# Moving the build of a bias table from SyncE's queue early in layer 0 to GpSimd's queue late in layer 0

### Which function is being tuned?

```python
for layer in range(DEPTH):
    mod_lat = jnp.split(silu(c) @ ada_w[layer] + ada_b[layer], 6)       # and mod_ctx from c_ctx
    h = modulate(x, pre_mix_g[layer], mod_lat[0], mod_lat[1])
    p = h @ (even_w_in if layer == 0 else odd_w_in)
    a, b = (mla(p), swa(p)) if layer == 0 else (na(p, na_rpb), gqa(p))
    x = x + mod_lat[2] * rms_norm(concat(a, b) @ w_out, post_mix_g[layer])
    h = modulate(x, pre_ffn_g[layer], mod_lat[3], mod_lat[4])
    x = x + mod_lat[5] * rms_norm(conv_ffn(h), post_ffn_g[layer])
# in na(): the only reader of na_rpb [8 heads, 15, 31]
bias = rpb[:, dr_idx[None, :, None], dc_idx[:, None, :]]                # one value per pair of a query and a key
s_loc = q @ k.T * scale + bias
```

### What was edited?

The zeroing, the load, the scaling and the store of the table all go to GpSimd's program and queue, in one piece, right after the store of modulation row 19 of layer 1 and ahead of those of rows 20 to 23. The semaphore `tz_ready` is gone; GpSimd waits for its own steps and for the load. The sizes, the values and the one wait of the reader (`tz_out` in layer 1) stay.

```diff
@@ sync, ahead of the input projection of layer 0
             x_moves("norm0", range(2, NT))
-            sp.wait_ge(tz_ready, 1)
-            sp.dma_start(rpb[:, 48:48 + 31], I["na_rpb"][0].rearrange("h r c -> (h r) c")).then_inc(tz_in, 16)
@@ sync, after the head loads of SWA, ahead of norm1's
                 head_loads(names[1], ATT[layer][1], (names[0], ATT[layer][0]))
-                if layer == 0:
-                    sp.wait_ge(tz_ready, 2)
-                    sp.dma_start(toeplitz[:, :].rearrange("r (c x) -> r c x", x=TZ_W),
-                                 rpb[:, 0:TZ_W].unsqueeze(1).to_broadcast([8 * 15, GRID_W, TZ_W])).then_inc(tz_out, 16)
@@ gpsimd
-            Q.memset(rpb[:, :], 0.0).then_inc(tz_ready, 1)
             pool.wait_ge(o_lo, 1)
             norm("norm0")
-            pool.wait_ge(tz_in, 16)
-            Q.tensor_scalar(rpb[:, :], rpb[:, :], 1.0 / NA.scale, 1.0, ALU.mult, ALU.mult).then_inc(tz_ready, 1)
 
             in_projection(0)
...
             run_loop(pool, 0, FT // 2 - 2, lambda i: [ada_store(1, i * 2 + (T0 + 2 + k), k, i * 2 + (2 + k))
                                                       for k in range(2)])
+            own.inc(Q.memset(rpb[:, :], 0.0))
+            own.wait()
+            pool.dma_start(rpb[:, 48:48 + 31], I["na_rpb"][0].rearrange("h r c -> (h r) c")).then_inc(tz_in, 16)
+            pool.wait_ge(tz_in, 16)
+            own.inc(Q.tensor_scalar(rpb[:, :], rpb[:, :], 1.0 / NA.scale, 1.0, ALU.mult, ALU.mult))
+            own.wait()
+            pool.dma_start(toeplitz[:, :].rearrange("r (c x) -> r c x", x=TZ_W),
+                           rpb[:, 0:TZ_W].unsqueeze(1).to_broadcast([8 * 15, GRID_W, TZ_W])).then_inc(tz_out, 16)
             for g in range(FT - 2, ADA_UNITS):
                 ada_store(1, T0 + g, g % 2, g)
             norm("norm2")
```

More of the change, by code:

```diff
@@ L293, in build @@
         dve_self, act_self, pool_self = sem("dve_self"), sem("act_self"), sem("pool_self")
-        tz_in, tz_ready, tz_out = sem("tz_in"), sem("tz_ready"), sem("tz_out")
+        tz_in, tz_out = sem("tz_in"), sem("tz_out")
         block = ctx.enter_context(nc.Block())
```

### What did one profiled run look like?

How to read it: one execution, slowest core, us unless ns; L and a number is a source line. 1 busy time by engine, 2 the same in 40 slices (tenths; PEclk the granted TensorE clock), 3 DMA queues, 4 the chain that set the end, 5 groups by cost and what they waited for, 6 DMA issues and landing times.

```text
span 1810.5 us, 26964 instructions
## 1 busy us (share of the span) xinstructions
PE 1699.8 (94%) x10042; PEld 1359.8 (75%) x10042; DVE 1020.5 (56%) x1927; ACT 645.8 (36%) x1089; POOL 268.8 (15%) x394
## 2 busy tenths in 40 slices
PE   5898799899999999999999989998999899999996
PEld 1877466567798888888888778876677788888885
DVE  3666455572746777767785672167642644344454
ACT  2413455563422122121324342245543332323351
POOL 0413233230300000000000031145320200000000
PEclk9999899999999999999999999999999999999998
DMA  8578522274451434434243543363403433332233
GB/s 306 167 252 282 138 69 63 45 87 145 135 145 48 139 104 128 124 108 140 94 135 110 174 163 128 109 188 66 127 1 105 140 93 93 97 104 66 93 128 116
DMA packets 265529, 224.27 MB, mean 124 GB/s; under 512 B 75225, under 2 KB 226137, under 8 KB 265433
## 3 DMA queue, kind: packets, MB, share of 16 engines
q1 hardware_dynamic: 257370, 206.42, 39.1%
q0 software_dynamic: 6048, 14.87, 2.2%
q10 hardware_dynamic: 2016, 1.71, 0.3%
HBM read 193.71 MB, written 29.25 MB: 123 GB/s over the span
## 4 chain that ended last, share of the span: by engine, by line
PE 83%; DVE 5%; ACT 3%; DMA 3%; issue 2%; SPq 1%; POOL 1%; ACTq 0%; DVEq 0%
PE ps L1195 29%; PE ps L823 10%; PE ps L825 10%; PE ps L824 10%; PE ps L1017 5%; PE ps L1099 4%; PE ps L1062 4%; PE ps L1205 2%; PE ps L1054 1%; PE ps L880 1%; ACT arena L1492 1%; PE ps L1179 1%; PE ps L1180 1%; PE ps L1181 1%; PE ps L1069 1%
## 5 line engine op out<-in xcount | busy, mean ns | idle before, releaser
L823 PE MATMUL ps<-w_hi,act_hi 128*128 128x512 f32 (+2 forms) x952 | 369.3, 388 | 7.0 <-DVE act_lo L1681 6.1
L1681 DVE TENSOR_TENSOR w_lo<-w_raw,w_hi 128x2048 fp32r<-128x2048 f32 (+3 forms) x114 | 209.5, 1838 | 278.3 <-ACT w_hi L1346 278.3
L825 PE MATMUL ps<-w_hi,act_lo 128*128 128x512 f32 (+2 forms) x952 | 365.3, 384 | 0.0
L824 PE MATMUL ps<-w_lo,act_hi 128*128 128x512 f32 (+2 forms) x952 | 365.1, 384 | 0.0
L1195 PE MATMUL ps<-act_lo,w_hi 128*128 128x512 f32 (+1 forms) x912 | 277.8, 359 | 0.0
L1195 PE MATMUL ps<-act_hi,w_hi 128*128 128x512 f32 (+1 forms) x912 | 276.1, 357 | 0.0
L1346 ACT ACTIVATE w_hi<-w_raw 128x2048 fp32r<-128x2048 f32 (+3 forms) x110 | 172.3, 1567 | 287.2 <-PE ps L825 252.2
L1195 PE MATMUL ps<-act_hi,w_lo 128*128 128x512 f32 (+1 forms) x912 | 274.3, 355 | 0.0
L823 PEld LDWEIGHTS ps<-w_hi,act_hi 128*128 128x128 f32 x952 | 180.0, 189 | 47.3 <-issue 8.9
L825 PEld LDWEIGHTS ps<-w_hi,act_lo 128*128 128x128 f32 x952 | 179.7, 189 | 34.2
L824 PEld LDWEIGHTS ps<-w_lo,act_hi 128*128 128x128 f32 x952 | 179.9, 189 | 32.9
(11 more groups left out here) (127 smaller groups left out, 2002.6 us busy)
## 6 DMA issues: line engine op xcount, KB each, us to landing
arena<-in_ada_w SPq DMA_DIRECT2D x44, 1024.0 KB, 9.1
w_raw<-in_ffn_up SPq DMA_DIRECT2D x88, 512.0 KB, 5.2
w_raw<-in_ffn_down SPq DMA_DIRECT2D x88, 256.0 KB, 3.1
w_raw<-in_odd_w_in SPq DMA_DIRECT2D x20, 512.0 KB, 4.6
arena<-mods SPq DMA_DIRECT2D x16, 512.0 KB, 6.7
proj_odd<-arena POOLq DMA_DIRECT2D x26, 256.0 KB, 2.5
x_after_mix<-arena SPq DMA_DIRECT2D x10, 512.0 KB, 2.9
arena<-x_after_mix SPq DMA_DIRECT2D x10, 512.0 KB, 5.1
```

What stands on the lines that cost most here:

```text
L823: mm(out_, s_hi, m_hi, start=start, stop=False)
L824: mm(out_, s_hi, m_lo, start=False, stop=False)
L825: return mm(out_, s_lo, m_hi, start=False, stop=stop)
L1681: V.tensor_sub(out_, full, hi.bitcast(fp32)).then_inc(sem_, 1)
```

### How fast was the old version?

| | before |
|---|---|
| median of 3 runs | 1812.17 us (1808.18 to 1812.77) |
| the profiled execution: its own time, its span | 1812.17 us, 1810.5 us |
| TensorE matmul busy | 1699.8 us (94% of the span) |
| VectorE, ScalarE, GpSimd busy | 1020.5, 645.8, 268.8 us |
| share of the chain of waits on TensorE | 83% |
| granted TensorE clock, mean over the span | 0.984 |
| DMA, mean over the span | 124 GB/s |
| one 1 x 128 add of `late_evac`, median | 284 ns |
| stretch 412 to 420 us, from SWA to the output projection: TensorE busy, granted clock | 5.43 of 8 us, 0.79 |

### What was predicted before the run?

TensorE, busy in all of 41 us, was taken as the bound, so only delays reaching it count. From about 1812 us, 0 to 1 us gained, about 10 us lost, 1 to 2 us by clock: 1822 us, range 1810 to 1842 us.

### Did it help?

Run time went up by 1.0%.

The change makes the kernel slower: 1828.47 us median (1826.64 to 1830.84) against 1812.47 us before (four runs each), a ratio of 1.010 (95% interval 1.0086 to 1.0114). The profiled execution took 1824.68 us, with a span of 1823.0 us.

The account below looks back on a forecast made before the run.

Parts of the forecast that it names:

- Nothing is gained where the store was taken away: Under SWA, where the store was issued at 374.4 us and nothing waited on it: 0 to 1 us gained.
- The store shares the engines and lands near 970 us: In the down-projection: the store starts near 916.5 us, shares DMA engines already 0.44 held, and lands near 970 us.
- the time unchanged if the store landed by 957 us: Strongest other side: store lands by 957 us, nothing waits, 1812 us (1811 us with the small gain); chance of same 0.30.
- Weight loads have over 10 us of slack and absorb it: In the down-projection, beside the table's store: weight loads have over 10 us of slack and should absorb the sharing.
- The store of modulation row 20 stands behind the table, and VectorE stands still for its slot of `late_row` for about 13 us: On GpSimd's queue: row 20's store waits behind the table; VectorE, needing the slot at 956.67 us, stands about 13 us.
- TensorE loses about 10 us and 1 to 2 us by its clock: After VectorE's wait, with 2.6 us of slack: TensorE loses about 10 us, and 1 to 2 us more if its clock falls.

### Why the time was right and the reason wrong

The kernel became slower because one store of 3.9 MB, sent in one piece in the middle of the down-projection, was under way for 38.9 us, with 65.7% of the DMA engines' time from 913 to 953 us, and a weight load that shares them came 27.0 us after ScalarE stood ready for it. TensorE stood 17.1 us; with about 2.5 us at the lower clock after that, the stretch from 906 to 994 us took 19.7 us more. That the length in one piece is the cause is shown by the same store cut into four parts, from the same queue and in the same stretch: no wait for weights, TensorE busy without a gap, and 68.5 us between the stores of modulation rows 19 and 23, as before. The loads passed between the parts, whose packets left pauses of 6 to 8 us. The moment of issue alone does not explain it: moved alone and whole, issued as close behind a modulation row's store as three of the parts were, the store cost 13.4 us in this stretch. The profiled span rose by 12.5 us and the median by 16.0 us, less than the 19.7 us of the stretch: in the profile 6.3 us are gained behind the last output stores, which no run explains.

Point by point:

- *Nothing is gained where the store was taken away.* Right as far as the runs tell. Modulation row 19 was stored at 906.2 us instead of 907.9, but kernels with the same early part came out on both sides of that, from 904.3 us (with the store in runs of 4,064 bytes) to 909.1 us (with the store from ScalarE's queue). One visible source is the granted clock: before, at 416 us, TensorE's matmuls come 0.43 us apart for some 3 us; after, they do not.
- *The store shares the engines and lands near 970 us.* Wrong, and in the direction that mattered. Issued at 913.4 us it landed 38.9 us later, at 952.3 us, nearly as fast as before (37.8 us). The prediction had the time unchanged if the store landed by 957 us; it did, and the time rose all the same. It was the loads that paid: from 930 to 940 us the store had 81.6% of the engines and SyncE's loads 15.5%.
- *Weight loads have over 10 us of slack and absorb it.* This is the step that failed. The slack was about right: in the change and its variants TensorE's wait is ScalarE's less some 9 to 10 us (27.0 and 17.1 in the change; 20.8 and 11.0, 15.4 and 5.5, 13.3 and 3.5 in others). But the load was late by far more, 27.0 us. The prediction let the sharing delay the store, gave the loads' own delay no size, and put its effect at nothing.
- *The store of modulation row 20 stands behind the table, and VectorE stands still for its slot of `late_row` for about 13 us.* The first half is right: that store took 29.8 us to land instead of 4.8. The second did not happen. It landed at 952.5 us (922.67 plus 29.8), and by the schedule before, 1.8 us sooner, VectorE would have wanted the slot at 954.9 us. In the run itself VectorE came there at 974.5 us, held up by the weights; no wait for this landing is in the trace.
- *TensorE loses about 10 us and 1 to 2 us by its clock.* It lost 17.1 and about 2.5 us, by the wait for weights. The clock's part was of the right kind: after a gap of 17 us the matmuls ran 0.43 us apart for about 5 us.

So 1822 us lay near the measured 1828.47 us by luck: the wait that it was built on did not come, and one that it had put at nothing did.

What made the store so heavy on the loads is shown in part. From GpSimd's queue it moved in packets of nine rows, each with a packet time of about 0.49 us against 0.10 us for one of SyncE's, from 930 to 940 us in about equal numbers (267 and 258). The Trainium skill, "DMA: Bandwidth & Descriptors", section "SWDGE vs HWDGE vs iDMA", says that software-made and hardware-made descriptors feed different queues inside each engine and that the engine goes round-robin between them; the packet counts of that stretch agree, those of the 5 us before it do not (145 and 77). For two hardware queues they do not look like turns of one packet each: with the store sent from ScalarE's queue, one row a packet, it moved 1,547 packets against 681, and ScalarE still waited 15.4 us. The Trainium skill has in the same section packets of at most 4,096 bytes as the preferred size; here they were 4,572 bytes, and 8,128 with the longer runs, and the measurement decides. Sending the store from ScalarE's queue, which changes its packets too (1820.56 us), or in runs of 4,064 bytes (1817.80 us) took away most of the loss in the stretch, not all of it: 7.2 and 5.3 us of the 19.7 are left. Cutting the 1 MB load of modulation weights that stood ahead of the late ones to an eighth still left a wait of 20.8 us, so that load is a smaller part, and how the engines divide their time between queues stays open.

### What carries over to other kernels?

A transfer that nothing waits for is not free when it shares DMA engines with a stream that something does wait for. Before moving one, set the time for which it runs in one piece beside the slack of that stream: here 38.9 us beside 9 to 10 us that TensorE can bridge. Four pieces, whose packets ran for 6 to 9 us with 6 to 8 us between them, fitted where one did not. Do not assume that the queues share equally; read each queue's share of the engines in a stretch where both are busy.

### What was not expected of the hardware?

- A store of 508-byte rows is sent by GpSimd's queue as packets of nine rows (4,572 bytes, 0.49 us each), by SyncE's and ScalarE's as one row a packet (0.07 us on SyncE's queue, alone). With runs of 4,064 bytes GpSimd's queue sent two a packet (0.57 us).
- The engines moved 147 GB/s from 916 to 957 us both before and after, at 0.44 and 0.86 busy: busy share is no measure of bytes.
- From the issue of the last pair of output stores to the end of the profile it took 8.4 to 8.7 us in five of these profiles (the change, and with the store in four parts, moved alone, with the load of row 22 cut, and with the table behind row 23) and 14.8 to 15.0 us in three (before, and with the store from ScalarE's queue or in runs of 4,064 bytes), with the same work. It shows in the profiles of before and after, whose spans differ by 12.5 us where the medians differ by 16.0. The medians go the same way: in the five kernels with the short end they rose by 3.7 to 7.6 us less than the profile lost in the down-projection, in the two changed ones with the long end by 0.7 to 1.6 us more. No run here tells what decides it.
